# Eight of the 128 expert blocks of the second layer get their activations as whole fp32 products during the top-16 selection

## The chip, the cores and the metric

The kernel runs on one core of one Trainium2 chip. The metric is the device time of one execution in microseconds (us). Two stacks of layers are computed in one launch: block a, twice (its second pass is "the second layer" here), then block b, twice. The change touches the second pass of block a alone.

## The reference, cut to what matters

Block a ends with a mixture of 16384 experts. Each of 256 tokens scores 128 first-half keys and 128 second-half keys for each of 8 heads, keeps the best 16 of each half, keeps the best 16 of their sums, and adds the outputs of the experts so chosen.

```python
def peer_ffn(h, w_q, sub_keys, expert_u, expert_v):
    ...
    v1, i1 = lax.top_k(s1, PEER_TOPK)
    v2, i2 = lax.top_k(s2, PEER_TOPK)
    cand = (v1[..., :, None] + v2[..., None, :]).reshape(n_tok, PEER_HEADS, PEER_TOPK * PEER_TOPK)
    cidx = (i1[..., :, None] * PEER_NKEYS + i2[..., None, :]).reshape(n_tok, PEER_HEADS, PEER_TOPK * PEER_TOPK)
    top, pos = lax.top_k(cand, PEER_TOPK)
    eidx = jnp.take_along_axis(cidx, pos, axis=-1)
    gate = jax.nn.softmax(top, axis=-1).astype(h.dtype)
    ...
        u = expert_u[ec]
        act = jax.nn.gelu(jnp.einsum('td,thkd->thk', hc, u), approximate=False)
        return jnp.einsum('thk,thkd->td', gc * act, expert_v[ec])
```

## The kernel before, in words

The kernel does not gather experts. It walks over all 128 blocks of 128 experts (block i holds the experts whose first key is i) and computes for every token the activation of every expert; the gates, which are zero where an expert was not chosen, do the selection. All engines run programs written out by hand; each engine takes its instructions in order, and semaphores tie the engines together. Nothing is scheduled by a planner.

The second layer's part after the mixing goes through four stages.

1. **Routing.** PE computes the queries of head h (line 797, `queries`) and their scores against the keys (L1051, `route`). ACT copies both out of PSUM (L1543, L1550).
2. **Selection.** For each head DVE finds the best 16 of each half (`lists`, L2215 to L2227); ACT turns them into 64 candidate sums (`candidates`, L1557 to L1562); DVE finds the best 16 of these (`best_of`). Then `pick_keys` (L1353 to L1393, on DVE and a part on POOL) finds the keys, ACT takes the exponentials (L1595), DVE the sums and quotients (L2263 to L2267), and PE turns the three lists `pairs` (L849). While this runs, PE has nothing else to do.
3. **Gates.** In 32 steps of 8 tokens DVE, POOL and ACT write one-hot rows into `slab[:, 1]`, PE multiplies them (L1102), and ACT copies the gates of all experts into `G` (L1620). `G` takes the whole front of `arena`, where the selection had its tiles before.
4. **Experts.** For block i: SP loads `u[i]` and `v[i]`, 512 KB each, into two places each (`expert_u`, `expert_v`, both in `slab[:, 0]`). The fp32 numbers are split into a high fp32r part, made by ACT (`u_high` L1635 into `utr`, `v_high` L1649 into `vr`), and the rest, made by DVE (`u_low` L2293, `v_low` L2311). `activations` (L1117) multiplies tokens by `u` as three fp32r products of the halves (high by high, high by low, low by high), 24 matmuls of 256 columns. ACT applies gelu (L1642), DVE multiplies by the gates and splits the product into `wtr` (`weighted`, L2301 to L2305), and `combine` (L1128) adds the values into `acc`, 12 matmuls of 512 columns.

`utr`, `wtr` and the PSUM tile `prob_ps` have two places each, `vr` has one. The order on PE in the expert stage is activations 0, activations 1, combine 0, activations 2, combine 1, and then activations i, combine i - 1 in a loop of four blocks. ACT goes `u_high(i + 1)`, `gelu(i)`, `v_high(i)`, and DVE goes `u_low(i + 1)`, `weighted(i)`, `v_low(i)`. SP issues `u[m + 1]` when `u_low(m - 1)` is done and then `v[m]` when `v_low(m - 2)` is done.

Of the kernel before, what the change touches and what calls it, by code (L numbers as in the profile page):

```python
# [7 lines left out]
F32 = mybir.dt.float32  # L8
# [3 lines left out]
ALU = mybir.AluOpType  # L12
# [45 lines left out]
PLAIN = 24  # L58

# [158 lines left out]
def two_blocks(nc, io, out):  # L218
    ctx = ExitStack()
    with ctx:  # L220
# [75 lines left out]
        y_full = Signal(sem("y_full"), a=1)  # L296
        layer_done = Signal(sem("layer_done"), a=1, b=1)
# [42 lines left out]
        expert_v = slab[:, 0, 2 * D:4 * D].rearrange("p (q d) -> p q d", q=PLACES)  # L340
        sr = Region(small)
# [74 lines left out]
        pairs = rb.take(3, T, PH * PK)  # L416
        assert rb.at <= NKEYS * S, rb.at
# [171 lines left out]
        def slabs_a(sp, l):  # L589
# [29 lines left out]
            v = io["peer_v"][l].rearrange("(n p) d -> n p d", p=P)  # L619
            sp.wait_ge(*accs.full_at("a", l, "wq2"))  # L620
            sp.sem_inc(passed["sp"], 1)
            for q in range(PLACES):
                sp.dma_start(expert_u[:, q], u[q]).then_inc(u_in[q].sem, 16)
                sp.dma_start(expert_v[:, q], v[q]).then_inc(v_in[q].sem, 16)

            def next_u(i, q):

                sp.wait_ge(*ut_dve.at("a", l, i - 1))
# [13 lines left out]
            next_u(2, 0)  # L642
            if l == DEPTH - 1:
                with sp.Fori(0, NKEYS // 2 - 2) as it:
                    for q in range(2):
                        next_pair(it * 2 + (2 + q), q)
                next_pair(NKEYS - 2, 0)
            else:
                with sp.Fori(0, PLAIN // 2) as it:
# [121 lines left out]
        def _(pe):  # L771
# [143 lines left out]
            for l in range(DEPTH):  # L915
# [150 lines left out]
                if l == 0:  # L1066
# [9 lines left out]
                    for s in (7, 8):  # L1076
# [9 lines left out]
                        pe.sem_inc(ada_sum, 1)  # L1086
                pe.wait_ge(*pairs_ready.at("a", l, 1))
# [21 lines left out]
                def activations(i, m):  # L1109

                    pe.wait_ge(*ut_act.at("a", l, i + 1))
                    pe.wait_ge(*ut_dve.at("a", l, i + 1))
                    if not (isinstance(i, int) and i < 2):
                        pe.wait_ge(*gelu_done.at("a", l, i - 1))
# [6 lines left out]
                def combine(i, m, first=False, last=False):  # L1121
# [3 lines left out]
                    for t in range(T):  # L1125
                        for k, (wh, vh) in enumerate(HALVES):
                            for n in range(2):
                                ins = pe.matmul(y_ps[:, t, n, :], wtr[:, m % 2, wh, t * P:t * P + P],  # L1128
                                                vr[:, vh, n * 512:n * 512 + 512],
# [9 lines left out]
                activations(0, 0)  # L1139
                activations(1, 1)  # L1140
                combine(0, 0, first=True)
                activations(2, 2)
                combine(1, 1)
# [6 lines left out]
                if l == DEPTH - 1:  # L1150
                    with pe.Fori(0, NKEYS // 4 - 1) as it:
                        four(it * 4 + 3)
# [245 lines left out]
        def _(act):  # L1398
# [81 lines left out]
            for l in range(DEPTH):  # L1480
# [109 lines left out]
                else:  # L1590
                    candidates(PH - 1)
# [37 lines left out]
                def u_high(i, m, place):  # L1629

                    act.wait_ge(*u_in[m % 2].at("a", l, place + 1))
# [1026 lines left out]
```

## Time and profile before

| what | us |
|---|---|
| median of 3 runs | 3261.3 (3260.16 to 3261.54) |
| the profiled execution, its own time | 3258.42 |
| its span | 3256.6 |
| second layer: end of routing on PE to the turn of `pairs` | 1341.4 to 1386.4 |
| second layer: gates | 1388.8 to 1475.4 |
| second layer: experts | 1475.4 to 2203.7 |

The profiled execution lies 2.9 us under the median of the runs, and 1.8 us of it lie around its span. Times in the trace count from the span's start. A busy row of PE can overlap the next, since matmuls are pipelined: the distance between the starts of two groups is what a group costs. An fp32 matmul stands as two records in the trace, an fp32r matmul as one. A row of the timeline gives start, duration, engine, line, operation, tiles and count, and in brackets how long the engine had been idle and whose work ended that.

### The profile page before, as it was taken

To read this page: it belongs to the slowest core of one execution; us is meant where nothing else is said; L and a number is where in the kernel's file an instruction comes from. 1 tells how busy PE (TensorE), PEld (TensorE's weight loads), DVE (VectorE), ACT (ScalarE), POOL (GpSimd) and SP (SyncE) were. 2 spreads that over 40 slices of the span, in tenths; PEclk is the share of its full clock that TensorE was granted. 3 is DMA by queue.
4 is the path that set the end of the run, shared out by engine and by line. 5 is a ranking of instruction groups with operands and counts; after the bars stand their busy time and mean duration, and the time that the engine had idled before them with its cause. 6 is when DMAs were issued, how large, how long until landed. Compare 5 with 4: busy or idle time off the path is not lost.

```text
span 3256.6 us, 48482 instructions
## 1 busy us (share of the span) xinstructions
PE 2983.2 (92%) x17234; PEld 2545.5 (78%) x17234; DVE 1954.1 (60%) x3630; ACT 1281.2 (39%) x2043; POOL 274.4 (8%) x387
## 2 busy tenths in 40 slices
PE   8897899999999888479999999998989898999798
PEld 4574798999999766468999999987874787976597
DVE  4659866777777633995666665655542654643463
ACT  0235743444444311484444444444430434431233
POOL 0017600000000000580000000000000000000000
PEclk9899999999999988799999999998999899999899
DMA  8432156666666522104555656554333454333354
GB/s 304 180 125 78 45 188 208 226 234 228 229 229 229 201 93 78 53 1 155 185 188 184 199 188 196 189 173 159 117 135 124 143 183 162 128 127 123 129 182 142
DMA packets 130881, 524.22 MB, mean 161 GB/s; under 512 B 18061, under 2 KB 28173, under 8 KB 108105
## 3 DMA queue, kind: packets, MB, share of 16 engines
q1 hardware_dynamic: 120728, 508.13, 45.6%
q10 hardware_dynamic: 10034, 14.52, 1.3%
q8 instruction: 72, 1.18, 0.1%
q14 instruction: 47, 0.39, 0.0%
HBM read 519.44 MB, written 3.16 MB: 160 GB/s over the span
## 4 chain that ended last, share of the span: by engine, by line
PE 78%; issue 8%; DVE 6%; ACT 6%; DVEq 1%; ACTq 1%; DMA 0%; POOL 0%; PEldq 0%; SPq 0%; POOLq 0%; PEld 0%
PE prob_ps L1117 23%; PE acc L1128 22%; PE acc L836 6%; PE acc L776 4%; PE acc L821 3%; PE acc L797 3%; PE acc L1302 3%; PE acc L1317 3%; PE acc L1278 3%; PE turn_ps L904 2%; ACT arena L1620 2%; PE turn_ps L849 1%; PE acc L878 1%; ACT arena L1610 1%; ACT slab L1612 1%
## 5 line engine op out<-in xcount | busy, mean ns | idle before, releaser
L1117 PEld LDWEIGHTS prob_ps<-hTr,utr 128*128 128x128 f32 x6144 | 774.8, 193 | 36.9 <-issue 18.4
L1117 PE MATMUL prob_ps<-hTr,utr 128*128 128x256 f32 x6144 | 786.3, 285 | 11.5 <-DVE utr L2293 6.9
L1128 PE MATMUL acc<-vr,wtr 128*128 128x512 f32 x3072 | 748.5, 393 | 5.4 <-DVE vr L2311 5.4
L1128 PEld LDWEIGHTS acc<-vr,wtr 128*128 128x128 f32 x3072 | 563.2, 189 | 112.7 <-issue 6.5
L2311 DVE TENSOR_TENSOR vr<-slab,vr 128x1024 fp32r<-128x1024 f32 x256 | 313.7, 1225 | 440.5 <-ACT vr L1649 440.5
L1649 ACT CAST vr<-slab 128x1024 fp32r<-128x1024 f32 x256 | 268.4, 1049 | 608.6 <-PE acc L1128 608.6
L2293 DVE TENSOR_TENSOR utr<-slab,utr 128x1024 fp32r<-128x1024 f32 x256 | 311.8, 1219 | 15.0 <-ACT utr L1635 15.0
L1635 ACT CAST utr<-slab 128x1024 fp32r<-128x1024 f32 x256 | 267.5, 1046 | 4.6 <-issue 4.6
L1879 POOL TENSOR_TENSOR small<-small 128x2 f32<-128x2 f32 (+3 forms) x18 | 24.4, 1355 | 2820.8 <-DVE small L1951 1510.7
L2523 DVE TENSOR_TENSOR slab_lo<-slab,w_hi 128x2048 fp32r<-128x2048 f32 x64 | 143.8, 2288 | 127.0 <-ACT w_hi L1852 127.0
L1642 ACT ACTIVATE arena<-prob_ps 128x256 f32<-128x256 f32 x256 | 98.5, 385 | 229.2 <-PE prob_ps L1117 229.2
L1852 ACT CAST w_hi<-slab 128x2048 fp32r<-128x2048 f32 x64 | 119.3, 1906 | 166.0 <-DMA slab<-in_pack_b 150.8
L849 PE MATMUL turn_ps<-ident,arena 128*128 128x128 f32 (+1 forms) x336 | 67.3, 363 | 126.7 <-DVE arena L1369 47.7
L2371 DVE TENSOR_TENSOR slab_r<-slab,arena_r 128x2048 fp32r<-128x2048 f32 (+1 forms) x52 | 115.8, 2258 | 112.2 <-ACT arena_r L1726 88.7
L1102 PE MATMUL acc<-slab 128*128 128x128 f32 x1024 | 134.1, 287 | 40.6 <-ACT slab L1612 29.8
L849 PEld LDWEIGHTS turn_ps<-ident,arena 128*128 128x128 f32 (+1 forms) x336 | 51.3, 184 | 148.3 <-DVE arena L1369 48.7
L1102 PEld LDWEIGHTS acc<-slab 128*128 128x128 f32 x1024 | 124.0, 199 | 50.9 <-DVE slab L2284 41.5
L797 PE MATMUL acc<-hT,slab 128*128 128x256 f32 x704 | 159.4, 387 | 1.7 <-issue 1.7
L1317 PE MATMUL acc<-w_hi,uTr 128*128 128x512 f32 x512 | 157.9, 390 | 2.3 <-issue 2.3
L1900 POOL TENSOR_SCALAR slab<-iota,arena 128x128 f32<-128x128 f32 x256 | 154.1, 617 | 44.4 <-ACT arena L1338 29.2
L2280 DVE TENSOR_SCALAR slab<-iota,arena 128x128 f32<-128x128 f32 x512 | 152.4, 367 | 3.5 <-PE acc L1102 3.3
L797 PEld LDWEIGHTS acc<-hT,slab 128*128 128x128 f32 x704 | 136.1, 195 | 22.1 <-issue 3.7
(262 smaller groups left out, 3963.7 us busy)
## 6 DMA issues: line engine op xcount, KB each, us to landing
slab<-in_pack_b SPq DMA_DIRECT2D x132, 1024.0 KB, 4.9
slab<-in_peer_u SPq DMA_DIRECT2D x256, 512.0 KB, 4.5
slab<-in_peer_v SPq DMA_DIRECT2D x256, 512.0 KB, 3.4
arena<-in_pack_a SPq DMA_DIRECT2D x84, 512.0 KB, 4.9
slab<-in_pack_a SPq DMA_DIRECT2D x40, 1024.0 KB, 7.0
slab<-in_pack_b SPq DMA_DIRECT2D x4, 832.0 KB, 5.4
arena<-in_pack_a SPq DMA_DIRECT2D x2, 1024.0 KB, 18.4
arena<-in_norm_g ACTq DMA_DIRECT2D x4, 512.0 KB, 8.0
```

What stands on the lines that cost most here:

```text
L797: ins = pe.matmul(dst, w(k, a, P), lhs[:, k, :], start=(k == 0), stop=(k == KD - 1))
L836: ins = pe.matmul(dst[:, t, 0:n], hT_r[hp][:, 4 * h + k, t * P:t * P + P], proj_operand(u0 + h, wp)[:, k, a:a + n], start=(h == 0 and k == ...
L1102: ins = pe.matmul(gate_ps[:, n % 2, q * P:q * P + P], rows[:, n % 2, 1, q, :], rows[:, n % 2, 0, q, :], start=True, stop=True)
L1117: ins = pe.matmul(prob_ps[:, m % 2, 0:S], utr[:, m % 2, uh, k * P:k * P + P], hTr[:, hh, k, :], start=(k == 0 and n == 0), stop=(k == KD - ...
L1128: ins = pe.matmul(y_ps[:, t, n, :], wtr[:, m % 2, wh, t * P:t * P + P], vr[:, vh, n * 512:n * 512 + 512], start=first and k == 0, stop=las ...
L1317: ins = pe.matmul(dst[:, t, :], uTr[:, up, 4 * j + k, t * P:t * P + P], mlp_operand(u, wp)[:, k, :], start=(j == 0 and k == 0 and m == 0), ...
L1635: act.copy(utr[:, m % 2, 0], expert_u[:, m % 2]).then_inc(ut_act.sem, 1)
L1649: act.copy(vr[:, 0], expert_v[:, m % 2]).then_inc(v_hi.sem, 1)
L1900: ins = nc.gpsimd.tensor_scalar(rows[:, n % 2, 1, q, :], iota[:], pairsT[:, 1, tok:tok + 1], None, ALU.is_equal)
L2280: dve.tensor_scalar(rows[:, n % 2, 0, q, :], iota[:], pairsT[:, 0, tok:tok + 1], pairsT[:, 2, tok:tok + 1], ALU.is_equal, ALU.mult)
L2293: dve.tensor_tensor(utr[:, m % 2, 1], expert_u[:, m % 2], utr[:, m % 2, 0].bitcast(F32), ALU.subtract).then_inc(ut_dve.sem, 1)
L2311: dve.tensor_tensor(vr[:, 1], expert_v[:, m % 2], vr[:, 0].bitcast(F32), ALU.subtract)\
```

## The change

Everything hangs on `EARLY = (0, 8)`: nothing in the first layer, 8 blocks in the second.

- SP loads `u[0]` to `u[7]` in four transfers of 1 MB into a new tile `early_u`, 32 KB per partition in `arena`, behind the last query weights and ahead of the wait for `wq2`. It no longer loads `u[0]` and `u[1]` into `expert_u`.
- PE computes the activations of these blocks straight behind the routing and ahead of the turn of `pairs`, from fp32 `early_u` and fp32 `hT`, 8 matmuls of 256 columns a block, into the two places of `prob_ps`.
- ACT applies gelu to them into a tile `early`, which lies where `expert_u` lies: three of them ahead of the last head's candidates, five behind.
- The expert stage opens with combine 0 to 6, then activations 8, combine 7, activations 9, combine 8, activations 10, combine 9 and the loop. Blocks 0 to 7 need no `u_high`, `u_low` or gelu there.
- For blocks 0, 2, 4 and 6 the halves of `v` lie in the still unused second place of `utr` (`v_place`), so that `v` has two places during the opening.
- SP loads `v[2]` to `v[5]`, then `u[8]` (when four of the early activations are weighted), `v[6]` to `v[8]`, `u[9]` (when eight are), and then goes on in pairs.

```diff
@@ SP @@
+            for q in range(EARLY[l] // 2):
+                sp.dma_start(early_u[:, 2 * q:2 * q + 2], u[2 * q:2 * q + 2].rearrange("q p d -> p q d"))\
+                    .then_inc(early_in[q], 16)
             sp.wait_ge(*accs.full_at("a", l, "wq2"))
             sp.sem_inc(passed["sp"], 1)
             for q in range(PLACES):
-                sp.dma_start(expert_u[:, q], u[q]).then_inc(u_in[q].sem, 16)
+                if not EARLY[l]:
+                    sp.dma_start(expert_u[:, q], u[q]).then_inc(u_in[q].sem, 16)
                 sp.dma_start(expert_v[:, q], v[q]).then_inc(v_in[q].sem, 16)
...
+                if isinstance(i, int) and i < EARLY[l] + 2:
+                    sp.wait_ge(*wt_ready.at("a", l, 4 * (i - EARLY[l] + 1)))
+                else:
+                    sp.wait_ge(*ut_dve.at("a", l, i - 1 - EARLY[l]))
@@ PE @@
+                for i in range(EARLY[l]):
+                    pe.wait_ge(early_in[i // 2], 16)
+                    if i >= 2:
+                        pe.wait_ge(early_done, i - 1)
+                    for k in range(KD):
+                        ins = pe.matmul(prob_ps[:, i % 2, 0:S], early_u[:, i, k * P:k * P + P], hT[:, k, :],
+                                        start=(k == 0), stop=(k == KD - 1))
+                    ins.then_inc(early_full, 1)
                 pe.wait_ge(*pairs_ready.at("a", l, 1))
...
+                if EARLY[l]:
+                    for i in range(EARLY[l] - 1):
+                        combine(i, i, first=i == 0)
+                    for i in range(EARLY[l], EARLY[l] + 3):
+                        activations(i, i)
+                        combine(i - 1, i - 1)
@@ ACT @@
-                    candidates(PH - 1)
+                    for i in range(EARLY[l]):
+                        if i == 3:
+                            candidates(PH - 1)
+                        act.wait_ge(early_full, i + 1)
+                        act.activation(early[:, i], prob_ps[:, i % 2, 0:S], ACT.Gelu).then_inc(early_done, 1)
...
+                for i in range(EARLY[l] + 3):
+                    if i + 1 >= EARLY[l]:
+                        u_high(i + 1, i + 1, (i + 1) // 2)
+                    if i >= EARLY[l]:
+                        gelu(i, i)
                     v_high(i, i, i // 2)
@@ DVE @@
+                    if isinstance(i, int) and i < EARLY[l]:
+                        dve.wait_ge(early_done, i + 1)
+                        if i >= 2:
+                            dve.wait_ge(*v_used.at("a", l, i - 1))
+                        dve.tensor_tensor(g, early[:, i], row, ALU.mult)
```

What stands in a row on three engines, in the second layer. PE from the last head's scores on, before: the turn of `pairs`, the gates, and the opening of the expert stage up to its loop.

```order
L1051 MATMUL acc<-arena 128x128 x8
L849 MATMUL turn_ps<-ident,arena 128x128 x6
L1102 MATMUL acc<-slab 128x128 x256
L1117 MATMUL prob_ps<-hTr,utr 128x256 x48
L1128 MATMUL acc<-vr,wtr 128x512 x12
L1117 MATMUL prob_ps<-hTr,utr 128x256 x24
```

And the same place after (L1114 are the whole products; of the seven combines three stand here).

```order
L1073 MATMUL acc<-arena 128x128 x8
L1114 MATMUL prob_ps<-hT,arena 128x256 x64
L871 MATMUL turn_ps<-ident,arena 128x128 x6
L1132 MATMUL acc<-slab 128x128 x256
L1160 MATMUL acc<-utr,wtr 128x512 x12
L1160 MATMUL acc<-vr,wtr 128x512 x12
...
L1160 MATMUL acc<-utr,wtr 128x512 x12
L1149 MATMUL prob_ps<-hTr,utr 128x256 x24
```

64 fp32 matmuls now stand between the scores and the turn of `pairs`, and seven combines stand in a row where the split activations stood. ACT from the last head's candidates to the exponentials, before:

```order
L1557 CAST arena<-arena 128x2x32 [waits lists_ready]
L1561 ACTIVATE arena<-arena 128x16
L1561 ACTIVATE arena<-arena 128x8 x3
L1561 ACTIVATE arena<-arena 128x4 x4
L1562 ACTIVATE arena<-arena 128x8
...
L1595 ACTIVATE arena<-arena 128x256 [waits top_ready]
```

And after, from the table load ahead of the first early gelu on (L1634 is the gelu, L1638 the exponentials):

```order
L1634 ACT_TABLE_LOAD
L1634 ACTIVATE slab<-prob_ps 128x256 [waits early_full] x3
L1596 CAST arena<-arena 128x2x32 [waits lists_ready]
L1600 ACTIVATE arena<-arena 128x16
...
L1634 ACTIVATE slab<-prob_ps 128x256 [waits early_full] x5
L1638 ACT_TABLE_LOAD
L1638 ACTIVATE arena<-arena 128x256 [waits top_ready]
```

The last candidates stand behind three gelus, the exponentials behind eight, and two table loads are new there; the one ahead of the expert stage's first gelu stays. SP from the last query weights to its loop, before:

```order
L562 DMA slab<-in_pack_a 128x2048 [waits acc_full0]
L562 DMA slab<-in_pack_a 128x2048
L623 DMA slab<-in_peer_u 128x1024 [waits acc_full0]
L624 DMA slab<-in_peer_v 128x1024
...
L630 DMA slab<-in_peer_u 128x1024 [waits ut_dve]
```

And after:

```order
L572 DMA slab<-in_pack_a 128x2048 [waits acc_full0]
L572 DMA slab<-in_pack_a 128x2048
L631 DMA arena<-in_peer_u 128x2x1024 x4
L638 DMA slab<-in_peer_v 128x1024 [waits acc_full0]
L638 DMA slab<-in_peer_v 128x1024
L653 DMA slab<-in_peer_v 128x1024 [waits v_lo] x4
L647 DMA slab<-in_peer_u 128x1024 [waits wt_ready]
L653 DMA slab<-in_peer_v 128x1024 [waits v_lo] x3
L647 DMA slab<-in_peer_u 128x1024 [waits wt_ready]
```

The four early transfers stand straight behind the last weights, and in the opening the `v` loads follow one another with `u[8]` and `u[9]` between them.

## Rows read from the trace of the kernel before

**Rows 1.** The page: the span, and the shares of the chain by line.
```profile
span 3256.6 us, 48482 instructions
...
PE prob_ps L1117 23%; PE acc L1128 22%; PE acc L836 6%; PE acc L776 4%; PE acc L821 3%; PE acc L797 3%; PE acc L1302 3%; PE acc L1317 3%; PE acc L1278 3%; PE turn_ps L904 2%; ACT arena L1620 2%; PE turn_ps L849 1%; PE acc L878 1%; ACT arena L1610 1%; ACT slab L1612 1%
```

**Rows 2.** Timeline of PE, end of the routing to the turn of pairs.
```profile
1332.47 7.07 PE L797 MATMUL acc<-hT,slab 128*128 128x256 f32 x32
1339.38 2.00 PE L1051 MATMUL acc<-arena 128*128 128x128 f32 x16
1386.38 1.84 PE L849 MATMUL turn_ps<-ident,arena 128*128 128x128 f32 x6 [45.00 <-DVE arena L1369]
```

**Rows 3.** Timeline of ACT, the last two heads' candidates and the exponentials.
```profile
1346.87 0.24 ACT L1557 CAST arena<-arena 128x64 f32<-128x64 uint32 x1 [1.77 <-DVE arena L2227]
...
1350.27 0.28 ACT L1562 ACTIVATE arena<-arena 128x8 f32<-128x8 f32 x1
1354.80 0.24 ACT L1557 CAST arena<-arena 128x64 f32<-128x64 uint32 x1 [4.24 <-DVE arena L2227]
...
1376.08 0.42 ACT L1595 ACTIVATE arena<-arena 128x256 f32<-128x256 f32 x1 [17.60 <-DVE arena L2259]
```

**Rows 4.** Timeline of DVE: start of the last best_of, first reader of the exponentials.
```profile
1373.10 0.34 DVE L2215 MAX8 arena<-arena 128x8 f32<-128x64 f32 x2
...
1386.24 0.41 DVE L2263 TENSOR_REDUCE small<-arena 128x16 f32<-128x256 f32 x1
```

**Rows 5.** Windows: stretch, length, busy PE, PEld, DVE, ACT, POOL, granted clock, DMA, GB/s.
```profile
1346.00:1351.00 5.00, 0.00 (x0) 0.00 (x0) 4.54 (x33) 3.68 (x19) 4.69 (x4) 0.50 0.01 2
...
1478.00:1479.00 1.00, 1.00 (x9) 1.00 (x10) 0.85 (x1) 0.63 (x1) 0.00 (x0) 0.89 0.12 25
1479.00:1480.00 1.00, 1.00 (x6) 1.00 (x6) 0.00 (x0) 0.00 (x0) 0.00 (x0) 0.50 0.86 299
...
1481.00:1483.00 2.00, 2.00 (x14) 2.00 (x14) 0.08 (x1) 0.50 (x2) 0.00 (x0) 0.70 0.60 227
```

**Rows 6.** Timeline of all engines, opening of the second layer's expert stage.
```profile
1477.35 1.28 ACT L1642 ACT_TABLE_LOAD   x1
...
1477.86 7.48 PE L1117 MATMUL prob_ps<-hTr,utr 128*128 128x256 f32 x48 [3.47 <-DVE utr L2293]
...
1482.92 0.43 DVE L2301 TENSOR_TENSOR arena<-arena 128x256 f32<-128x256 f32 x1 [4.07 <-ACT arena L1642]
1483.42 0.30 DVE L2303 CAST wtr<-arena 128x256 fp32r<-128x256 f32 x1
...
1483.79 0.43 DVE L2305 TENSOR_TENSOR wtr<-arena,wtr 128x256 fp32r<-128x256 f32 x1
...
1488.34 3.04 PE L1117 MATMUL prob_ps<-hTr,utr 128*128 128x256 f32 x24
1488.59 1.05 ACT L1649 CAST vr<-slab 128x1024 fp32r<-128x1024 f32 x1 [2.82 <-PE acc L1128]
...
1489.67 1.23 DVE L2311 TENSOR_TENSOR vr<-slab,vr 128x1024 fp32r<-128x1024 f32 x1 [1.98 <-ACT vr L1649]
...
1491.06 0.33 SPq L636 DMA_DIRECT2D slab<-in_peer_v  x1
...
1491.21 2.91 PE L1128 MATMUL acc<-vr,wtr 128*128 128x512 f32 x12
```

**Rows 7.** Timeline of PE, a combine at the stage's end (block 126).
```profile
2193.71 2.91 PE L1128 MATMUL acc<-vr,wtr 128*128 128x512 f32 x12
```

**Rows 8.** DMA: issues by line, KB each, median us to landing (page; 1484 to 1540; 1310 to 1330).
```profile
slab<-in_pack_a SPq DMA_DIRECT2D x40, 1024.0 KB, 7.0
...
slab<-in_peer_v SPq DMA_DIRECT2D x10, 512.0 KB, 3.4
...
slab<-in_peer_v SPq DMA_DIRECT2D x2, 512.0 KB, 6.0
```

**Rows 9.** Timeline of SP's queue: the last weights of the second layer's first half.
```profile
1265.34 43.91 SPq L562 DMA_DIRECT2D slab<-in_pack_a  x6
```

More of the change, by code:

```diff
@@ L296, in two_blocks @@
         y_full = Signal(sem("y_full"), a=1)
+        early_in = [sem(f"early_in{q}") for q in range(EARLY[1] // 2)]
+        early_full, early_done = sem("early_full"), sem("early_done")
         layer_done = Signal(sem("layer_done"), a=1, b=1)
@@ L340, in two_blocks, with v_place @@
         expert_v = slab[:, 0, 2 * D:4 * D].rearrange("p (q d) -> p q d", q=PLACES)
+        early = slab[:, 0, 0:2 * D].rearrange("p (i s) -> p i s", s=S)
+        def v_place(l, i):
+            return utr[:, 1] if isinstance(i, int) and i < EARLY[l] and i % 2 == 0 else vr[:]
         sr = Region(small)
@@ L640, in next_pair @@
                 next_v(m, q % 2)
[L642 removed]
             if l == DEPTH - 1:
[L644 removed]
+                for i in range(2, 6):
+                    next_v(i, i % 2)
+                next_u(8, 0)
+                for i in range(6, 9):
+                    next_v(i, i % 2)
+                next_u(9, 1)
+                with sp.Fori(0, (NKEYS - 10) // 2) as it:
                     for q in range(2):
[L646 to L647 removed]
+                        next_pair(it * 2 + (9 + q), 1 + q)
             else:
+                next_u(2, 0)
                 with sp.Fori(0, PLAIN // 2) as it:
@@ L1138, in _ @@
                     pe.wait_ge(ada_kept, 8)
[L1139 to L1143, printed above, removed]
+                if EARLY[l]:
[4 more added lines that the diff above has]
+                        combine(i - 1, i - 1)
+                else:
+                    activations(0, 0)
+                    activations(1, 1)
+                    combine(0, 0, first=True)
+                    activations(2, 2)
+                    combine(1, 1)
                 def four(first):
@@ L1150, in _ @@
                 if l == DEPTH - 1:
-                    with pe.Fori(0, NKEYS // 4 - 1) as it:
-                        four(it * 4 + 3)
+                    with pe.Fori(0, (NKEYS - EARLY[l]) // 4 - 1) as it:
+                        four(it * 4 + (EARLY[l] + 3))
                 else:
@@ L2325, in _ @@
                 if l == DEPTH - 1:
-                    with dve.Fori(0, NKEYS // 4 - 1) as it:
-                        four(it * 4 + 3)
+                    with dve.Fori(0, (NKEYS - EARLY[l]) // 4 - 1) as it:
+                        four(it * 4 + (EARLY[l] + 3))
                 else:
```

60 lines of the change are left out of this document (35 added, 25 removed).

## The prediction

> **What bounds the kernel now.** Start with the page [rows 1]: the two matmul lines of the expert stage hold 45% of the chain of waits, so a microsecond less work for PE in that stage should be a microsecond less in the end, if the other engines keep up. That they do is seen in the timeline: combine 1 starts at 1491.21 and combine 126 at 2193.71 [rows 6, 7], 125 blocks in 702.50, which is 5.62 us a block from first to last. Activations cost 2.87 of it (1488.34 to 1491.21) [rows 6], so combine costs 2.75. A shift of the eighth combine therefore carries over to the stage's end unchanged.
>
> Then look for room. PE stands still from 1341.38 to 1386.38, 45.00 us, until DVE has picked the keys [rows 2]. What PE does there is free as long as nobody waits for it.
>
> **Part 1: whole products in the pause.** The routing rows are the same kind of product (fp32 weights of 128x128, 256 columns of `hT`): 32 records are 16 matmuls in 7.07 us, and the next group starts 6.91 later (1332.47 to 1339.38) [rows 2], 0.43 a matmul. A block is 8 of them: 3.45 us at the full clock. The first two run straight behind the routing, about 1341.2 to 1348.1. The third waits for a free place of `prob_ps`, so for the first gelu, and that stands behind the candidates of head 6, which end at 1350.55 [rows 3]. A table load of 1.28 [rows 6] and a gelu of about 0.4 (estimated from the exponentials of the same size, 0.42 [rows 3]) follow: the third product starts near 1352.2.
>
> Now the clock. It is at half, 1.2 GHz (granted 0.50), in the pause, and it fell at about 1478.9 after PE had been still for 3.47 us and came back at about 1482.2, with PE at work since 1477.86 [rows 5, 6]. My pause from 1348.3 to 1352.2 is as long. I take the same dip: 3.3 us at half, 1.65 lost. So product 2 ends near 1357.3, then 3 to 7 follow at 3.45 each (1360.8, 1364.2, 1367.7, 1371.1, 1374.6), and gelu 7 ends near 1375.1. The last candidates, 3.7 long, start behind gelu 2 at 1357.8 instead of 1354.80 and end near 1361.5; DVE reads them at 1373.10 [rows 3, 4], cover 11.6. The exponentials need a table load again (1376.4) and end near 1376.9 instead of 1376.50; their first reader starts at 1386.24 [rows 3, 4], cover 9.3. PE itself is free 11.8 before the turn of `pairs` [rows 2]. Part 1 costs nothing on the path.
>
> The Trainium skill ("ScalarE: Activation LUTs", What ACT_TABLE_LOAD costs) gives each switch of tables a drain of 1380 ns beside the load of 1283. The load's length agrees with the row; a drain is not seen, since the load starts just as the copy ahead of it ends and the gelu behind it waits for PE anyway. By the page the covers above shrink to 10.2 and 6.5, and nothing else changes there.
>
> **Part 2: early loads.** Four transfers of 1 MB stand behind the last query weights, whose issue ends at 1309.25 [rows 9]. At 7.0 for such a transfer [rows 8], one after the other, they are in at 1337.3, ahead of 1341.2; in the other direction they could overlap. The first two blocks are in far earlier. `v[0]` and `v[1]` come behind them, with more than 130 us to spare. Cost: zero.
>
> **Part 3: the opening.** Before, PE started the stage at 1477.86. Now ACT splits `v[0]` while DVE weights block 0 (0.43, 0.30 and 0.43, from 1482.92 to 1484.22, so 1.30 with its drains [rows 6]) and then makes the low half (1.23): combine 0 starts near 1478.1, 0.2 later. PE's work from there to combine 8 was 10 activations and 8 combines; it is now 8 combines and 2 activations: 8 x 2.75 + 2 x 2.87 = 27.7. The dip comes again, on combine 0: 1.65.
>
> Waits between combines are new. Three loops turn, each over two blocks:
> - PE alone: 2 x 2.75 = 5.5.
> - Through DVE: combine to its real end 2.91, weighting 1.30, low half 1.23, and some 0.25 of signals (0.09 from the combine's end to ACT's copy and 0.15 from DVE's end to PE, by the starts [rows 6]): 5.7.
> - Through the load: 0.16 from the low half's end (1490.90) to the issue of the next `v` at 1491.06, landing 3.4, high half 1.05, low half 1.23 [rows 6, 8]: 5.9.
>
> So from combine 2 to combine 7 a block goes at up to 2.95 instead of 2.75: 6 x 0.2 = 1.2. The landing is the uncertain term. `v` alone took 3.4 in the stage, where it has the queue to itself for 1.2 us, and 6.0 when four transfers were issued at once [rows 8]; in the opening only `u[8]` and `u[9]` come between, so I take the near row, 3.4. With 6.0 the loop is 8.5 us, 4.25 a block, 1.3 more for each of five blocks: 6.5 more. The bound below is no wait at all, 1.2 less, and no dip, 1.65 less.
>
> The gelu's table load before activations 8's gelu has room: combine 7 and activations 9 stand on PE between. Combine 8 needs the high half of `v[8]` behind combine 7, and the chain from there (1.05 + 1.23) fits into activations 9 (2.87).
>
> By the page's drain the gelu of block 8 would be 1.4 later, `v[8]`'s split about as much, and combine 8 some 1.0 late. The sum would be 3240.5 by it. No row shows a drain, so the sum goes without.
>
> **The sum.** Combine 8 started at 1491.21 + 7 x 5.62 = 1530.55. It will start at 1478.1 + 27.7 + 1.65 + 1.2 = 1508.7. The gain is 21.8. It can also be read as 8 x 2.87 = 23.0 of activations saved, less 1.2 of waits. The loop behind it is the same loop with two turns less and the same distances, so nothing is given back. Profiled execution: 3258.4 - 21.8 = 3236.6. The median of the runs lies 2.9 above it: 3261.3 - 21.8 = 3239.5.
>
> **The rivals.**
> - **The clock stays at half for the products in the pause.** Products 2 to 7 take 6.9 each, to 1393.6; gelu 7, the table load and the exponentials end near 1395.9 instead of their reader's 1386.24: 9.7 late, as gates and experts then are. Gain 12.1, time 3249.2. For it: each product waits for a gelu two back, and a pause comes first. Against it: the clock came back 4.3 after PE took up work at 1477.86, and once running, no product here waits. Chance 0.07.
> - **The change does not do what it says: the opening is bound by its loads.** If the `v` loads took so long that a block still needed 5.62, all of the gain would be gone: 2 x 5.62 = 0.16 + landing + 2.28 gives a landing of 8.8, above the longest of rows 8, for a transfer half as large. Time 3261. Chance 0.04.
> - **Slower: the loop loses its pace.** SP takes its orders in a row, and a `v` load stands behind a `u` load's wait. If the loop settles with `v` later in that row than before, each of its 119 blocks can lengthen; from 0.18 us a block (21.8 over 119) the kernel is slower than before, and at 0.25 it takes 3239.5 + 29.8 = 3269. Against it: `v` is issued at 1491.06 and its copy can only start behind a combine, at 1499.83 for that block (1488.59 + 2 x 5.62), so it has 5.4 of slack beside the landing. Chance 0.03.
>
> **How the numbers follow.** The forecast has 0.86. Its own range is 3236.6 (no waits, no dip) to 3246.0 (landing 6.0); a little of the ends for the spread of the runs gives 3236.0 to 3246.5. This leaves out the three rivals, 0.14 together, so it is the range. A measurement of this kernel can tell about 0.2% from no change, 6.5 us. The forecast and the first rival are both faster by more: 0.93. The second is within: 0.04. The third is slower: 0.03.
>
> **What would show it.** Right: 128 fp32 records of the whole products between about 1341 and 1375, the turn of `pairs` still at 1386.4, seven combines in a row at 2.75 to 2.95 from about 1478.1 (the first one 4.4 long), combine 8 near 1508.7, and 5.62 a block from there. The first rival shows as a granted clock of 0.50 from 1353 to 1390 and a later turn of `pairs`. Loads show as ACT waiting for a DMA ahead of its copies of `v`. What would make me wrong: a wait in the opening that I have not listed, above all between block 7 and 10, where `u[9]` is issued only behind `v[8]` and ACT, DVE and PE change over.

## The result and the profile after

The changed kernel takes 3236.32 us (3229.29 to 3237.28, 4 runs), the kernel before 3261.42 beside it: a ratio of 0.9923, with a 95% interval of 0.9909 to 0.9936, so 25.1 us less. The profiled execution took 3236.21 (before: 3258.42), 22.2 less. Forecast were 3239.5 and a gain of 21.8.

The page of the changed kernel, span and chain by line (`activations` is L1149 now, `combine` L1160). It answers to [rows 1]: the two lines held 45% of the chain and hold 43%.

```profile
span 3234.3 us, 48577 instructions
...
PE prob_ps L1149 22%; PE acc L1160 21%; PE acc L858 7%; PE acc L798 4%; PE acc L843 3%; PE acc L819 3%; PE acc L1341 3%; PE acc L1356 3%; PE acc L1317 3%; ACT arena L1663 2%; PE turn_ps L926 2%; PE turn_ps L871 1%; PE acc L900 1%; ACT arena L1653 1%; ACT slab L1655 1%
```

Timeline of PE in the pause, against [rows 2]: start, length, engine, line, tiles, count, and in brackets the idle time before it with its releaser.

```profile
1340.53 2.00 PE L1073 MATMUL acc<-arena 128*128 128x128 f32 x16
1342.36 7.07 PE L1114 MATMUL prob_ps<-hT,arena 128*128 128x256 f32 x32
1353.55 22.63 PE L1114 MATMUL prob_ps<-hT,arena 128*128 128x256 f32 x96 [4.12 <-ACT slab L1634]
1387.56 1.84 PE L871 MATMUL turn_ps<-ident,arena 128*128 128x128 f32 x6 [11.38 <-DVE arena L1408]
```

The 128 records of the products (32 + 96) lie in the pause, and the turn of `pairs` still waits for DVE, 11.38 us after the last product. It comes 1.18 later than before (1387.56, 1386.38), but so does the end of the routing, which the change does not touch. The shift is older than the change: PE's turns that start at 1271.93 before start at 1273.19 here, and the first early load is issued only at 1310.44. So I measure what follows from the turn of `pairs`.

Timeline of ACT in the same stretch (L1634 is the gelu of a product, L1601 ends a set of candidates, L1638 are the exponentials), and the first reader of the exponentials on DVE:

```profile
1351.73 1.28 ACT L1634 ACT_TABLE_LOAD   x1
1353.02 0.66 ACT L1634 ACTIVATE slab<-prob_ps 128x256 f32<-128x256 f32 x2
...
1362.61 0.29 ACT L1601 ACTIVATE arena<-arena 128x8 f32<-128x8 f32 x1
...
1376.22 0.38 ACT L1634 ACTIVATE slab<-prob_ps 128x256 f32<-128x256 f32 x1 [3.07 <-PE prob_ps L1114]
1376.62 1.28 ACT L1638 ACT_TABLE_LOAD   x1
1377.91 0.42 ACT L1638 ACTIVATE arena<-arena 128x256 f32<-128x256 f32 x1
```

```profile
1387.42 0.41 DVE L2314 TENSOR_REDUCE small<-arena 128x16 f32<-128x256 f32 x1
```

Windows of the same kernel: stretch, length, busy PE, PEld, DVE, ACT, POOL, granted clock, DMA share, GB/s.

```profile
1353.00:1355.00 2.00, 1.45 (x4) 1.21 (x5) 1.85 (x11) 0.67 (x3) 1.86 (x3) 0.63 0.00 0
1355.00:1357.00 2.00, 2.00 (x6) 1.64 (x5) 1.85 (x15) 0.00 (x0) 1.74 (x2) 0.52 0.00 0
1357.00:1361.00 4.00, 4.00 (x20) 3.51 (x19) 3.56 (x17) 2.05 (x11) 3.09 (x7) 1.00 0.00 0
1361.00:1376.00 15.00, 15.00 (x71) 13.02 (x69) 14.18 (x24) 3.32 (x14) 11.35 (x9) 1.00 0.01 1
...
1480.00:1482.00 2.00, 2.00 (x6) 1.52 (x6) 1.61 (x3) 0.00 (x0) 0.00 (x0) 0.50 0.71 242
```

PE had been still for 4.12 us. The granted clock falls to 0.50 as the third product starts (about 1353.5, for a mean of 0.63) and is back at about 1356.9 (0.52 in the next window), so it is at half for 3.4 us. It falls again just behind the start of the first combine of the expert stage.

The opening of the expert stage, PE, against [rows 6]:

```profile
1479.50 4.58 PE L1160 MATMUL acc<-utr,wtr 128*128 128x512 f32 x12 [3.65 <-DVE utr L2369]
1483.92 2.90 PE L1160 MATMUL acc<-vr,wtr 128*128 128x512 f32 x12
1486.77 3.00 PE L1160 MATMUL acc<-utr,wtr 128*128 128x512 f32 x12
1489.61 2.88 PE L1160 MATMUL acc<-vr,wtr 128*128 128x512 f32 x12
1492.59 2.97 PE L1160 MATMUL acc<-utr,wtr 128*128 128x512 f32 x12
1495.40 2.92 PE L1160 MATMUL acc<-vr,wtr 128*128 128x512 f32 x12
1498.52 2.97 PE L1160 MATMUL acc<-utr,wtr 128*128 128x512 f32 x12 [0.20 <-DVE utr L2369]
1501.33 3.04 PE L1149 MATMUL prob_ps<-hTr,utr 128*128 128x256 f32 x24
...
1509.82 2.91 PE L1160 MATMUL acc<-vr,wtr 128*128 128x512 f32 x12
...
2172.98 2.91 PE L1160 MATMUL acc<-vr,wtr 128*128 128x512 f32 x12
```

Seven combines in a row, then the old alternation. Combine 8 starts 122.26 behind the turn of `pairs` (1509.82 - 1387.56); before it was 144.17 (1530.55 - 1386.38). That is 21.9 less. From combine 8 to combine 126 it is 663.16 in both kernels [rows 7]: nothing is given back. The spans differ by 22.3: the 21.9, less the 1.18 that is lost ahead of the pause, plus 1.6 by which the rest behind combine 126 is shorter.

ACT's copies of `v` in the opening, and the DMA issues from 1478 to 1500 (KB each, median us to landing), against [rows 8]:

```profile
1490.13 1.05 ACT L1697 CAST utr<-slab 128x1024 fp32r<-128x1024 f32 x1 [2.17 <-DMA slab<-in_peer_v]
```

```profile
slab<-in_peer_v SPq DMA_DIRECT2D x7, 512.0 KB, 3.5
slab<-in_peer_u SPq DMA_DIRECT2D x1, 512.0 KB, 4.3
```

For blocks 4 to 7 the copies wait for the loads, though PE shows only tenths of a microsecond of it.

### The profile page after: what moved, and what is told of

It reads as the page before. It is cut to its first block, busy times and chain, and to the rows that moved or that the text cites. A ratio compares the mean times of both kernels' runs of the same rounds, so it can differ in the third digit from the quotient of the medians.

```text
span 3234.3 us, 48577 instructions
## 1 busy us (share of the span) xinstructions
PE 2989.4 (92%) x17170; PEld 2544.4 (79%) x17170; DVE 1949.9 (60%) x3622; ACT 1276.4 (39%) x2037; POOL 274.2 (8%) x387
## 4 chain that ended last, share of the span: by engine, by line
PE 77%; issue 8%; ACT 6%; DVE 6%; DVEq 1%; ACTq 1%; DMA 1%; POOL 0%; PEldq 0%; SPq 0%; POOLq 0%; PEld 0%
PE prob_ps L1149 22%; PE acc L1160 21%; PE acc L858 7%; PE acc L798 4%; PE acc L843 3%; PE acc L819 3%; PE acc L1341 3%; PE acc L1356 3%; PE acc L1317 3%; ACT arena L1663 2%; PE turn_ps L926 2%; PE turn_ps L871 1%; PE acc L900 1%; ACT arena L1653 1%; ACT slab L1655 1%
## 5 line engine op out<-in xcount | busy, mean ns | idle before, releaser
L1149 PEld LDWEIGHTS prob_ps<-hTr,utr 128*128 128x128 f32 x5952 | 749.2, 192 | 33.1 <-issue 15.0
L1149 PE MATMUL prob_ps<-hTr,utr 128*128 128x256 f32 x5952 | 760.4, 284 | 8.3 <-DVE arena L2392 3.5
L1160 PE MATMUL acc<-vr,wtr 128*128 128x512 f32 x3024 | 736.4, 392 | 5.2 <-DVE vr L2369 5.2
L1160 PEld LDWEIGHTS acc<-vr,wtr 128*128 128x128 f32 x3024 | 553.8, 189 | 111.4 <-issue 6.4
L2344 DVE TENSOR_TENSOR utr<-slab,utr 128x1024 fp32r<-128x1024 f32 x248 | 302.0, 1218 | 14.0 <-ACT utr L1680 14.0
L1680 ACT CAST utr<-slab 128x1024 fp32r<-128x1024 f32 x248 | 259.3, 1046 | 9.5 <-issue 4.9
L819 PEld LDWEIGHTS acc<-hT,slab 128*128 128x128 f32 x704 | 135.6, 194 | 22.3 <-issue 3.7
```

The lines of the kernel that those rows point to most:

```text
L819: ins = pe.matmul(dst, w(k, a, P), lhs[:, k, :], start=(k == 0), stop=(k == KD - 1))
L1149: ins = pe.matmul(prob_ps[:, m % 2, 0:S], utr[:, m % 2, uh, k * P:k * P + P], hTr[:, hh, k, :], start=(k == 0 and n == 0), stop=(k == KD - ...
L1680: act.copy(utr[:, m % 2, 0], expert_u[:, m % 2]).then_inc(ut_act.sem, 1)
L2344: dve.tensor_tensor(utr[:, m % 2, 1], expert_u[:, m % 2], utr[:, m % 2, 0].bitcast(F32), ALU.subtract).then_inc(ut_dve.sem, 1)
```

## The experiments

The prediction claims three things: the products are free, the opening is worth a fixed sum per block, and what is lost in it is a dip of the clock (a stretch in which it is granted at half) and the turn of the loads. The runs take them one by one. Distances are from the turn of `pairs` to the start of combine 8, so that a shift ahead of the change does not enter.

### Are the products free? (thin)

```
-                    for k in range(KD):
+                    for k in range(1):
                         ins = pe.matmul(prob_ps[:, i % 2, 0:S], early_u[:, i, k * P:k * P + P], hT[:, k, :],
-                                        start=(k == 0), stop=(k == KD - 1))
+                                        start=True, stop=True)
```

> Left out: of each whole product in the pause only the first of its 8 matmuls is computed, so the activations of blocks 0 to 7 are wrong by seven eighths; loads, gelus, waits and the opening stay. Theory (the products lie wholly in PE's pause): the time of the changed kernel within 3 us, about 3233 to 3239; the turn of pairs starts as many us behind the routing's end as before (45.0), and combine 8 starts as far behind it as in the changed kernel. Rival (the products or their clock reach the path, or give something to the gates): 3 us or more away from the changed kernel.

Measured: 3234.17 us (3229.68 to 3238.65), ratio 0.9922 (0.9909 to 0.9935). PE of this kernel:

```profile
1386.99 1.84 PE L871 MATMUL turn_ps<-ident,arena 128*128 128x128 f32 x6 [24.93 <-DVE arena L1408]
```

PE stands 24.93 ahead of the turn instead of 11.38, and the turn comes 45.0 behind the routing's end as before. Seven eighths of the products' work are worth nothing on the path: they were under cover. Combine 8 starts 122.84 behind the turn (1509.83), against 122.26. The 0.6 comes with a stand of 0.72 ahead of combine 6: the load of its `v[6]` took 4.0 here and 3.5 in the changed kernel. A distance read from one trace can be off by that much; what the late load goes with stands under `warm`.

### What is a block worth? (four)

Four early blocks instead of eight, with the waits and places that follow from the number.

```
-EARLY = (0, 8)
+EARLY = (0, 4)
...
-                for i in range(2, 6):
+                for i in range(2, 4):
                     next_v(i, i % 2)
...
+                next_v(4, 0)
+                next_u(5, 1)
```

> Four blocks instead of eight. Theory (2.87 us of PE for each block, less 0.2 us a block of waits, one dip of the clock either way): gain 4 x 2.87 - 0.2 - 0.6 = 10.7 us against the kernel before on the trace's path, so about 3250.7 against 3261.4, and combine 8 at about 11 us later than in the changed kernel. Rival (a fixed gain from the second place of v or from the new order of the opening): 15 us or more are kept.

Measured: combine 8 at 1522.38, the turn at 1389.64, so 132.74, which is 11.4 less than before and 10.5 more than with eight blocks. So four blocks are worth half of eight on the path. By time the kernel gained 7.4 us (3251.08; ratio 0.9974, 0.9963 to 0.9986, which is 4.6 to 12.1 us); 11.4 lies inside that interval, so the timing does not contradict the trace and does not confirm it closely.

### What is the second place of `v` worth? (oneplace, oneplace_warm)

In the change `v` of even early blocks goes to `utr[:, 1]`, which is free there. Here all go to `vr`, so that each split waits for the combine before it.

```
-            return utr[:, 1] if isinstance(i, int) and i < EARLY[l] and i % 2 == 0 else vr[:]
+            return vr[:]
...
-                        if i >= 2:
-                            act.wait_ge(*v_used.at("a", l, i - 1))
+                        if i >= 1:
+                            act.wait_ge(*v_used.at("a", l, i))
```

> v has one place again: the halves of every block lie in vr, so that each combine of the opening stands behind copy and low half of its own v. Theory: a block of the opening takes 2.91 + 0.09 + 1.05 + 1.23 + 0.15 = 5.4 us instead of 2.9, seven times: 17.5 us lost of the 22, time about 3254, and PE waits 2.5 us for DVE ahead of each of the first combines. Rival (loads bind the opening at 2.95 anyway and the second place is worth little): within 5 us of the changed kernel.

Measured: 3260.25 us, ratio 1.0005 (0.9996 to 1.0014). The whole gain is gone, where I had expected part of it to stay. PE, and the windows of this kernel:

```profile
1482.40 4.58 PE L1160 MATMUL acc<-vr,wtr 128*128 128x512 f32 x12 [3.65 <-DVE vr L2369]
1489.52 4.59 PE L1160 MATMUL acc<-vr,wtr 128*128 128x512 f32 x12 [2.54 <-DVE vr L2369]
```

```profile
1490.00:1492.00 2.00, 2.00 (x6) 1.54 (x5) 0.50 (x2) 0.00 (x0) 0.00 (x0) 0.50 0.72 238
...
1493.00:1494.00 1.00, 1.00 (x5) 0.56 (x3) 0.00 (x0) 0.00 (x0) 0.00 (x0) 1.00 0.00 0
```

Between two combines PE stands for 2.54, and the clock falls once in every turn, between 0.6 us ahead of the combine's start and 0.3 behind it: the first seven combines take 4.58, 4.59, 4.45, 4.37, 4.33, 4.32 and 4.30 instead of 2.91, and they come 6.9 to 7.1 apart. I had priced the wait alone. The theory formed from this was that the clock is the missing half; the next kernel keeps the wait, but fills it with products of the identity matrix whose result nobody reads (14 ahead of the first combine, 9 behind each of the first seven).

```
+                    pe.wait_ge(early_done, EARLY[l])
+                    for n in range(14):
+                        pe.matmul(prob_ps[:, 0, 0:P], ident[:], ident[:], start=True, stop=True)
...
+                        for n in range(9):
+                            pe.matmul(prob_ps[:, 0, 0:P], ident[:], ident[:], start=True, stop=True)
```

> v with one place, and PE filled with products of the identity (128x128 fp32, nobody reads them): 14 ahead of combine 0 and 9 behind each combine of the opening. In the run with one place the first seven combines stood 6.9 to 7.1 us apart, each 4.3 to 4.6 long. Theory (the alternation of 2.9 busy and 2.5 idle held the clock at half; the second place pays through the chain copy, low half, combine, and through the clock): with PE kept busy the combines stand 5.4 to 5.6 apart and take 3.0, and the time is 9 to 11 us under that of one place alone, about 3250. Rival (the clock had nothing to do with it, something else made the combines long): still 6.9 apart.

Measured: 3252.37 us, ratio 0.9981 (0.9971 to 0.999), 7.9 less than with the stands left empty, where I had expected 9 to 11.

```profile
1479.16 3.00 PE L1160 MATMUL acc<-vr,wtr 128*128 128x512 f32 x12
1482.00 2.17 PE L1178 MATMUL prob_ps<-ident 128*128 128x128 f32 x18
1484.70 2.98 PE L1160 MATMUL acc<-vr,wtr 128*128 128x512 f32 x12 [0.54 <-DVE vr L2374]
```

```profile
1481.00:1516.00 35.00, 31.79 (x195) 27.72 (x194) 14.81 (x25) 7.86 (x8) 0.00 (x0) 1.00 0.32 110
```

The clock is granted in full throughout, a combine takes 3.0, and they come 5.5 apart. From the turn to combine 8 it is 139.03, where `oneplace` has 146.48. So the second place is worth 24.2 on the path (146.48 - 122.26): six stands of 2.54 are 15.2, and what combines 1 to 6 take above 2.91 each, by the lengths listed, is 8.9. (Two small terms cancel: a combine behind a stand cannot overlap the one before by 0.16, six times, and the changed kernel has 0.9 of waits of its own.) The clock's part, combine 0's dip of 1.7 included, is 10.6, and the identity products gave back 7.5 of it. The other 3.1 are about what these products cost on the path themselves: combine 0 comes 0.6 later behind the turn (92.59 instead of 91.97), the combines come 5.52 apart instead of 2.91 + 2.54 = 5.45 (0.4 over six), and activations 8 stand 2.0 longer behind combine 6 (4.75 instead of 2.75), with nine of them in between.

### Can the dip in the opening be saved? (warm, warm_half)

PE stands 3.65 ahead of combine 0, and combine 0 then takes 4.58. `warm` has 14 identity products there.

```
+                if l and EARLY[l]:
+                    pe.wait_ge(early_done, EARLY[l])
+                    for i in range(14):
+                        pe.matmul(prob_ps[:, 0, 0:P], ident[:], ident[:], start=True, stop=True)
```

> 14 idle products of the identity (128x128 fp32) into prob_ps, which nobody reads, fill PE's stand of 3.65 us between the last gates and combine 0. Theory: combine 0 starts at the same distance from the gates and takes 2.8 instead of 4.4 us; 1.6 us less, about 3234.7. Rival (clock dips are not bound to that stand): combine 0 stays at 4.4 us long.

Measured: 3235.37 us, ratio 0.993 (0.9916 to 0.9943), no difference from the changed kernel that the timing could tell. There is one trace of `warm`, and a difference of 0.6 on the path is no more than `thin` shows. On PE:

```profile
1479.53 3.00 PE L1164 MATMUL acc<-utr,wtr 128*128 128x512 f32 x12 [0.53 <-DVE utr L2373]
...
1495.14 2.98 PE L1164 MATMUL acc<-vr,wtr 128*128 128x512 f32 x12 [1.00 <-DVE vr L2373]
...
1509.17 2.91 PE L1164 MATMUL acc<-vr,wtr 128*128 128x512 f32 x12
```

The dip is gone (3.00 instead of 4.58), but combine 8 comes only 0.6 sooner (121.65 behind the turn, not 122.26). A new stand of 1.00 appears ahead of combine 5. SP's queue and ACT show what came late:

```profile
1481.81 6.39 SPq L653 DMA_DIRECT2D slab<-in_peer_v  x3
1488.31 0.37 SPq L647 DMA_DIRECT2D slab<-in_peer_u  x1
```

```profile
1492.69 1.05 ACT L1701 CAST vr<-slab 128x1024 fp32r<-128x1024 f32 x1 [2.95 <-DMA slab<-in_peer_v]
```

`v[5]` is the third of those issues, at 1487.88, and `u[8]` is issued 0.4 behind it. `v[5]` took 4.8 from issue to landing, where one alone took 3.4 [rows 8]. My theory was that the loads' loop, with `u[8]` beside `v[5]`, is the new bound. The DMA views do not bear it out for this load. These lines of them give issues in `warm` from 1487.5 to 1488.3, the queues of `warm` from 1489 to 1491, and issues in the changed kernel from 1489.1 to 1489.8, which is its own `v[5]`:

```profile
slab<-in_peer_v SPq DMA_DIRECT2D x1, 512.0 KB, 4.8
```

```profile
q8 instruction: 1, 0.02, 2.9%
```

```profile
slab<-in_peer_v SPq DMA_DIRECT2D x1, 512.0 KB, 3.4
```

In the changed kernel `u[8]` follows `v[5]` by the same 0.4, and `v[5]` still lands in 3.4; it is `u[8]` that takes 4.3. What `warm` has besides is one transfer of 0.02 MB on the queue `instruction` while `v[5]` is under way. The five traces with eight blocks and whole loads (the changed kernel twice, `thin`, `order8`, `warm`) have one such transfer each within the loads of `v[2]` to `v[8]`. The one load of `v` that is under way at its start takes 4.0 to 4.8 (`v[8]`, `v[7]`, `v[6]`, `v[7]`, `v[5]`), and 29 of the other 30 take 3.3 to 3.7. On `v[5]` and `v[6]` it reaches PE (stands of 1.00 and 0.72), on the later ones PE had room. So the slow load goes with that transfer in every trace; no run moves the transfer alone, and what decides when it comes is open.

To see what the size of the loads is worth, `warm_half` has the same identity products and loads half the columns of `v[2]` to `v[8]`.

```
-                sp.dma_start(expert_v[:, q], v[i]).then_inc(v_in[q].sem, 16)
+                if l and isinstance(i, int) and i < 9:
+                    sp.dma_start(expert_v[:, q, 0:512], v[i][:, 0:512]).then_inc(v_in[q].sem, 16)
+                else:
+                    sp.dma_start(expert_v[:, q], v[i]).then_inc(v_in[q].sem, 16)
```

> The kernel with 14 idle products ahead of combine 0, and of v[2] to v[8] only the first half (256 KB) is loaded, so the values of these blocks are partly wrong. In the run with whole loads the dip was gone (combine 0: 3.0 us) but combine 8 came only 0.6 sooner, and combine 5 waited 1.0. Theory (the loads' loop of 5.9 us for two blocks binds the opening): with half loads combines 1 to 6 go at 2.75 to 2.85, combine 8 comes 1.0 to 1.5 sooner than with whole loads, and ACT waits for no DMA ahead of its copies of v. Rival (DVE's loop, 5.7): combine 8 within 0.3 of the run with whole loads.

Measured in one execution: combine 8 is 121.03 behind the turn (1387.88 to 1508.91), 0.6 sooner than in `warm`, half of what my theory wanted and more than the rival's. ACT's first copies now wait for PE instead of a DMA, but the copy of `v[5]` still waits for its load:

```profile
1492.40 1.05 ACT L1704 CAST vr<-slab 128x1024 fp32r<-128x1024 f32 x1 [2.74 <-DMA slab<-in_peer_v]
```

The other half loads landed in 2.5 to 3.1, this one in 4.2, and again the transfer on the queue `instruction` falls into it. So the size of the `v` loads is part of the waits, but not of this stand (0.67 on PE).

### Does the order on ACT matter? (order8)

Gelu 0 moves ahead of head 6's candidates and gelu 3 ahead of the last ones, so that no product waits.

```
+                    if l and h == PH - 1:
+                        early_gelu(0)
...
-                    for i in range(EARLY[l]):
-                        if i == 3:
+                    for i in range(1, KEPT):
+                        if i == 4:
```

> The first early gelu, with its table load, stands ahead of head 6's candidates, where ACT was idle for 1.8 us; gelu 3 stands ahead of the last candidates. Theory: products 2 to 7 follow without PE's stand of 4.1 us and without a dip, so the products end 5.8 us sooner behind the routing's end, and nobody waits for them: the time stays within the spread of the changed kernel (3229 to 3239). Rival (PE's or ACT's part of the pause is on the path): the turn of pairs moves.

Measured in one execution: 3236.49 us. The products run without a stand or a dip, and the time stays where it was, since they only end further ahead of the turn (17.40 instead of 11.38); combine 8 is 122.23 behind it.

```profile
1343.07 27.79 PE L1115 MATMUL prob_ps<-hT,arena 128*128 128x256 f32 x128
```

It makes room for four more products of 3.45 us (13.8).

### More blocks (twelve, twelve_warm)

`twelve` fills that room: `u[8]` to `u[11]` go to `slab[:, 1]` behind the weights, and their products stay in PSUM until the stage, where ACT makes their gelus.

```
-EARLY = (0, 8)
+EARLY = (0, 12)
+KEPT = 8
...
+                for q in range(2):
+                    sp.dma_start(late_u[:, 2 * q:2 * q + 2],
+                                 u[KEPT + 2 * q:KEPT + 2 * q + 2].rearrange("q p d -> p q d"))\
+                        .then_inc(early_in[KEPT // 2 + q], 16)
...
+                    elif i >= KEPT:
+                        act.wait_ge(early_full, i + 1)
+                        act.wait_ge(*wt_ready.at("a", l, i - 1))
+                        act.activation(ga[:, i % 2, :], held(i), ACT.Gelu).then_inc(early_done, 1)
```

> Twelve blocks: u[8] to u[11] are loaded into the second slab behind the last query weights' use, and their products stay in the PSUM tile until the opening, where gelu is taken. Gelu order as in the run before this one. Theory: 12 x 3.45 = 41.4 us of products fit into PE's pause of 45.0 with 3.6 left, so the turn of pairs stays 45.0 behind the routing; four more blocks of the opening cost 2.95 instead of 5.62: combine 12 comes 4 x 2.67 = 10.7 us sooner than in the changed kernel, time about 3225.5. Rival (the pause is full: products or the gelus for the held blocks reach the path): 5 us or less gained.

Measured: 3221.83 us (3221.4 to 3222.7), ratio 0.9896 (0.988 to 0.9913), where the kernel before took 3255.58 beside it: 33.8 less. It beats both kernels of this study. I had expected 3225.5, but the kernel before is quicker here too than it was beside the changed kernel (3255.58, 3261.42). Of the 33.8 the path shows 32.8.

```profile
1370.68 13.98 PE L1132 MATMUL prob_ps<-hT,slab 128*128 128x256 f32 x64
1388.23 1.84 PE L885 MATMUL turn_ps<-ident,arena 128*128 128x128 f32 x6 [3.57 <-DVE arena L1426]
...
1522.05 2.91 PE L1178 MATMUL acc<-vr,wtr 128*128 128x512 f32 x12
```

That last row is combine 12, 133.82 behind the turn. In the changed kernel combine 12 would be 144.74 behind it (1509.82 + 4 x 5.62 - 1387.56): 10.9 sooner, for four blocks. Only 3.57 of the pause are left now, just over one product.

`twelve_warm` adds the 14 identity products ahead of combine 0 to that.

```
+                if l and EARLY[l]:
+                    wait_turned("a", l, "pairs0", "pairs1")
+                    for i in range(14):
+                        pe.matmul(turn_ps[:, 0, 0:P], ident[:], ident[:], start=True, stop=True)
```

> Twelve blocks and 14 idle products of the identity ahead of combine 0. Theory: combine 0 takes 2.8 instead of 4.4 us, but the loads' loop binds the combines behind it, so only about 0.7 us less than with twelve blocks alone, about 3225. Rival (the dip is worth its whole 1.6 us over a longer opening): 1.6 us less.

Measured: combine 12 is 132.48 behind the turn, 1.3 sooner, but the time is 3226.13 (3222.67 to 3228.45; ratio 0.9908, 0.9892 to 0.9925), 4.3 longer than `twelve`.

```profile
1480.47 3.00 PE L1182 MATMUL acc<-utr,wtr 128*128 128x512 f32 x12 [0.53 <-DVE utr L2401]
```

This is the cleaner test of the dip. No transfer on the queue `instruction` falls between 1480 and 1508 here, and from combine 0 to combine 12 it takes 40.50 instead of 41.85: of the 1.6 that the dip is worth 1.35 are kept, the rest goes in waits. I had expected 0.7, by the loads' loop; the rival (the whole 1.6) is nearer. The 4.3 of time are not explained by it: the trace of `twelve_warm` is 4.7 longer than that of `twelve` behind combine 126, in work that both kernels have alike, and why is open.

### Both kernels once more (before_again, after_again)

The first comparison gave 25.1 and its traces 21.9 on the path. Is there a gain of 3 us that the path does not show?

> The kernel before unchanged, for a second trace of it. Theory (the spread is clock dips of other length at the same places): the distance from the turn of pairs to combine 8 is 144.2 us again within 0.3, while the start of the second layer's parts and the span differ by up to 5 us from the first trace, with a granted clock that differs in the stretches ahead of it or behind it. Rival: the distance itself changes.

> The changed kernel unchanged, to have it and the kernel before in more runs on one chip. Theory (a gain of 21.9 on the path; what lay above it was the spread of single runs, which comes from dips of the clock at other places): the median gain is 19 to 25 us and both kernels spread by 4 us or more. Rival (the change gives 3 us more somewhere outside the stage's opening): 25 us or more again.

Measured: the changed kernel 3237.21 (3230.73 to 3240.15), ratio 0.9929 (0.9915 to 0.9942) against 3258.86: 21.7. Distances from turn to combine 8 repeat: 144.17 before, 122.22 after. The windows from 1160 to 1340, ahead of the pause, show what does not repeat; the first row is the kernel before, the second its second profile:

```profile
1160.00:1340.00 180.00, 160.64 (x719) 127.37 (x718) 84.55 (x346) 50.13 (x173) 23.94 (x25) 0.90 0.27 100
```

```profile
1160.00:1340.00 180.00, 158.35 (x700) 124.29 (x700) 83.02 (x336) 48.95 (x170) 22.50 (x24) 0.89 0.26 97
```

The granted clock is 0.90 in one and 0.89 in the other, and the turn of `pairs` comes at 1386.38 and at 1387.80. The same program runs through stretches of half clock of differing length, and its time moves by some us either way. The 19 runs of the kernel before beside `thin` go the same way: the quickest, 3252.79, has a mean granted clock of 0.956, the slowest, 3261.53, one of 0.953. One place is easy to see. The last combine of the stage stands behind 2.54 of stillness in every kernel (the first row is the changed kernel, the second `warm`):

```profile
2178.43 4.48 PE L1160 MATMUL acc<-vr,wtr 128*128 128x512 f32 x12 [2.54 <-DVE vr L2369]
```

```profile
2177.78 3.01 PE L1164 MATMUL acc<-vr,wtr 128*128 128x512 f32 x12 [2.54 <-DVE vr L2373]
```

The granted clock falls in it in the first and not in the second, for 1.5 us. The median of 25.1 was not found again and the path shows 21.9 and 22.0 in the two pairs of traces, so I take the 3 us to be of that kind; for the runs without a trace this is inferred.

## Why the prediction was right

**Part 1, products in the pause.** Right in each step, within 0.4. A product takes 3.45 at the full clock, as forecast; 32 records in 7.07 is the same number as in [rows 2]. With the shift of 1.18, product 2 was due at 1353.4 and started at 1353.55; the dip was there, 3.4 long where I had 3.3; gelu 7 ended at 1376.60, where 1375.1 + 1.18 = 1376.3 was due. Cover for PE was 11.8 by the sum and 11.38 by the trace, cover for the exponentials 9.3 and 9.1 (1378.33 to 1387.42). `thin` shows that the work itself is worth nothing on the path. The candidates ended at 1362.90, due at 1362.7.

The gelu starts 0.01 behind the end of its table load (1351.73 + 1.28 = 1353.01, start 1353.02), and so do the exponentials (1377.90, start 1377.91) and the gelu of block 8 in the opening (1505.39 + 1.28 = 1506.67, start 1506.68). The drain that the Trainium skill ("ScalarE: Activation LUTs", What ACT_TABLE_LOAD costs) puts beside the load is seen in none of them. The sum by it, 3240.5, was the wrong one to take.

**Part 2, early loads.** Right: the first product starts as the routing's last matmul ends (1342.36), with no wait for a load.

**Part 3, the opening.** Combine 0 was due 91.7 behind the turn and came after 91.94. From it to combine 8 I had summed 27.7 of work, 1.65 of dip and 1.2 of waits, 30.55; it took 30.32. Combine 0 lost 1.67 (4.42 to the next start, instead of 2.75), and combines 1 to 6 lost 0.91 together (17.41 for 6 x 2.75). The distance from the turn was 122.3 by the forecast and 122.26 in the trace.

Dip and waits were summed as two independent terms, and with twelve blocks they nearly are: without the dip 1.35 of its 1.6 are kept. In `warm` the waits seem to grow as the dip goes, from 0.9 to 1.8 (29.64 from combine 0 to combine 8, less 27.74 of work and 0.1 on combine 0). But 1.00 of that is the one stand ahead of combine 5, behind the load of `v[5]` that took 4.8. What the prediction did not have is this: a load of 512 KB can land 0.6 to 1.4 late beside a transfer of the queue `instruction`. It had 3.4 or, beside three others, 6.0. In the changed kernel the late one was `v[8]`, which had room, and that is luck: in `thin` it fell on `v[6]` and cost 0.6. `u[8]` took 4.3 to land and cost nothing.

One rounding stands in the sum. The loop through the load adds up to 0.16 + 3.4 + 1.05 + 1.23 = 5.84, which I carried as 5.9; with 5.84 the waits are 1.0 instead of 1.2, nearer to the 0.91 measured.

**The median.** The step that was off is the last one, which added 2.9 to the profiled execution because the median of the three runs stood that much above it. The changed kernel's median is 0.1 above its profiled execution. Over all runs shown here the kernel before ranges from 3252.79 to 3262.34, and its median beside the later kernels was 3258.44 and 3258.86, so 2.9 is an accident of one profile and few runs. That puts the forecast 3.2 above the median, and the measured time only 0.3 above the low end of the range, near 3236.6, which I had given to an opening without dip and waits. The trace has both, so it is luck that the time lies inside by that bound. Without the 2.9 the forecast would have been 3236.6, 0.3 off, and that is luck in part too, since the kernel's own runs go from 3229.29 to 3240.15.

**The rivals.** The clock did not stay at half for the products: 1.00 from 1357 on. (The rival's steps add up to 1395.7, not 1395.9; nothing hangs on it.) The opening was not bound at 5.62 a block; its pairs of combines took 5.7 to 5.9, the numbers of the loops through DVE and through the load. The loop did not lose its pace: 663.16 from combine 8 to combine 126 in both. But the first rival's mechanism exists where a wait falls between every two pieces of work, as `oneplace` shows: there it took 8.9 us on the path, and together with the stands more than the whole gain.

## What to carry to other kernels

Where an engine stands for tens of microseconds on another one, look for work of a later stage that depends on nothing computed in between; its worth is what it takes off the bound stage, and it is limited by the pause and by the places to keep its results (here eight blocks gave 21.9, twelve 32.8 on the path). Price a short wait on PE twice: by its length and by the slow work that may stand behind it, since in `oneplace` seven combines with 2.54 of standing between them were 1.4 to 1.7 longer each. And before a late load is put down to the load next to it, look at every queue of the DMA view in both kernels: here the neighbour was the same, and the transfer of the queue `instruction` was not.

## What the runs showed of the hardware

A clock that falls anew in every turn was not expected. In `oneplace` PE stood for 2.54 between pieces of work, and the granted clock fell once in each of seven turns. Identity products in the stands (2.17 busy, 0.54 still) kept it at 1.00 over 35 us, and PE with work that nobody reads was faster there than PE at rest, by 7.9 us of time. A stand of 2.54 does not always do it: ahead of the stage's last combine the granted clock stayed at 1.00 in `oneplace_warm`, `warm`, `warm_half` and `twelve` (the combine took 3.0), and fell to half in the other nine traces (4.46 to 4.58).

A load of 512 KB took 3.3 to 3.7 where it was alone or overlapped its neighbour in part, 4.3 where it was the later of two issued 0.4 apart (the earlier one still took 3.4), 6.0 where four were issued at once [rows 8], and 4.0 to 4.8 beside one transfer of 0.02 MB on the queue `instruction`, in each of five traces.
